# Multi-scale pooling by tile and channel group instead of by block of tokens

## What was changed

Pooling is cut by tile and group instead of by block: a PSUM bank holds one group's 512 columns (256 for the context). Every block of the tile, and the neighbouring block on each side, meets all columns that it reaches, up to 144, in one matmul, cut into two or three pieces where some of the columns have already been written. The two constants `BDG` and `BOF` become one, `BDW`. A latent tile and group takes 8 or 9 matmuls, a context group 3. VectorE copies a bank into one row of `H`. There are eight buffers `US` in place of six, and the planner's estimate for `bd` goes from 1.55 to 0.42 us.

```diff
-NUS = 6
+NUS = 8
...
+def band_blocks(ti):
+    own = blocks_of(ti)
+    return own if ti == CTX else [b for b in range(own[0] - 1, own[-1] + 2) if 0 <= b <= 15]
...
-        s["bd"] += [("bd", l, b) for b in q_blocks(l)]
+        s["bd"] += [("bd", l, ti, g) for ti in tiles_of(l) for g in range(4)]
...
-        return [("PE", ("bd", l, old if old in (15, 17) else old + 1))]
+        ti = tile_of_block(old)
+        return [("PE", ("bd", l, ti if old in (15, 17) or old % 4 < 3 else ti + 1, 3))]
...
-US = {"PE": {... "bd": 1.55, ...
+US = {"PE": {... "bd": 0.42, ...
...
-                    b = u[2]
-                    lo, hi = (16, 17) if b >= 16 else (0, 15)
-                    blocks = q_blocks(l)
-                    e.wait_ge(dve["U"], NTH[("U", l, min(b + 1, hi))])
...
-                    var = 0 if b == lo else (2 if b == hi else 1)
-                    for g in range(4):
-                        gs = slice(g * 128, (g + 1) * 128)
-                        mm = e.matmul(ps[0][:, gs], US[blocks.index(b) % NUS][:, gs], BDG[:, g * 3 + var, :], start=True, stop=False)
-                        if b > lo:
-                            mm = e.matmul(ps[0][:, g * 128:g * 128 + 8], US[blocks.index(b - 1) % NUS][:, gs], BOF[:, g * 2, :], start=False, stop=b == hi)
-                        if b < hi:
-                            mm = e.matmul(ps[0][:, g * 128 + 120:g * 128 + 128], US[blocks.index(b + 1) % NUS][:, gs], BOF[:, g * 2 + 1, :],
-                                          start=False, stop=True)
+                    ti, g = u[2:]
+                    t0, n, s = span(ti)
+                    own, around = blocks_of(ti), band_blocks(ti)
+                    lo, hi = (16, 17) if ti == CTX else (0, 15)
+                    if g == 0:
+                        e.wait_ge(dve["U"], NTH[("U", l, around[-1])])
+                        e.wait_ge(bdw_in, 16 * (l // 2 + 1))
+                    pieces, filled = [], [False] * n
+                    for b in own[0::2] + own[1::2] + [b for b in around if b not in own]:
+                        at = (b - own[0]) * 128 - 8
+                        for had, run in groupby(range(max(at, 0), min(at + 144, n)), lambda x: filled[x]):
+                            run = list(run)
+                            pieces.append((b, at, run[0], run[-1] + 1))
+                        a0, a1 = max(at, 0), min(at + 144, n)
+                        filled[a0:a1] = [True] * (a1 - a0)
+                    for b, at, a0, a1 in pieces:
+                        us = US[q_blocks(l).index(b) % NUS][:, g * 128:(g + 1) * 128]
+                        w0 = {lo: 144 - 8, hi: 280}.get(b, 0)
+                        mm = e.matmul(ps[0][:, a0:a1], us, BDW[:, g, w0 + a0 - at:w0 + a1 - at], start=(b, a0) == (pieces[0][0], pieces[0][2]), stop=(b, a0) == (pieces[-1][0], pieces[-1][2]))
                     mm.then_inc(pe["bd"], 1)
...
-                    e.tensor_copy(H[:, 0:4, b * 128:(b + 1) * 128], PS[PLAN.bank[u][0]].rearrange("p (g t) -> p g t", g=4)).then_inc(dve["bd"], 1)
+                    e.tensor_copy(H[:, g, t0:t0 + n], PS[PLAN.bank[u][0]][:, 0:n]).then_inc(dve["bd"], 1)
```

More of the change, by code:

```diff
@@ L3 @@
 from contextlib import ExitStack
+from itertools import groupby
 import concourse.bass as bass
@@ L404, in needs @@
         elif k == "bd":
-            out += [("DVE", ("U", l, min(u[2] + 1, 17 if u[2] >= 16 else 15))), ("POOL", ("consts", l))]
+            out += [("DVE", ("U", l, band_blocks(u[2])[-1])), ("POOL", ("consts", l))]
         elif k == "sc":
@@ L417, in needs @@
             b = blocks_of(u[2])[-1]
-            out += [("ACT", ("fold", l, 1, 3)), ("DVE", ("bd", l, b)), ("DVE", ("fi", l, b))]
+            out += [("ACT", ("fold", l, 1, 3)), ("DVE", ("bd", l, u[2], 3)), ("DVE", ("fi", l, b))]
         elif k == "Ag":
@@ L476, in needs @@
             if u[2] < 2 and l % 2 == 0:
-                out.append(("PE", ("bd", l, 15)))
+                out.append(("PE", ("bd", l, 3, 3)))
         elif k == "ab":
@@ L497, in needs @@
         elif k == "bd":
-            out.append(("PE", ("Q", l, tile_of_block(u[2]), 3)))
+            out.append(("PE", ("Q", l, u[2], 3)))
         elif k == "mk":
@@ L597, in rb_read_by @@
     return ("A",) + u[1:] if u[0] == "Ag" else u
-US = {"PE": {"s1": 1.73, "s2": 0.87, "mod": 0.95, "st": 0.5, "K": 1.73, "Q": 1.73, "rp": 0.25, "V": 2.1, "U": 1.73, "bd": 1.55, "sc": 0.45,
+US = {"PE": {"s1": 1.73, "s2": 0.87, "mod": 0.95, "st": 0.5, "K": 1.73, "Q": 1.73, "rp": 0.25, "V": 2.1, "U": 1.73, "bd": 0.42, "sc": 0.45,
              "pv": 0.8, "fold": 0.25, "O": 1.73, "Ag": 1.73, "A": 1.73, "B": 2.1, "S": 0.5, "C": 1.73},
@@ L816, in build @@
     id32 = din("id32", [128, 32])
-    bandsd = din("bands", [128, 12 * 128])
+    bandsd = din("bands", [128, 4 * 416])
     masksd = din("masks", [128, 2 * 128])
@@ L821, in build @@
     permd = din("permc", [128, 128])
-    bandod = din("bando", [128, 64])
     outT = nc.dram_tensor("outT", [D, S], F32, kind="ExternalOutput").ap()
@@ L889, in build @@
     DN = ae("DN", [128, 512], F32)
-    BDG = ae("BDG", [128, 12, 128], BF16)
-    BOF = ae("BOF", [128, 8, 8], BF16)
+    BDW = ae("BDW", [128, 4, 416], BF16)
     au = Area(ar0)
@@ L960, in build @@
         slab_in = [sem("slab_in%d" % i) for i in range(10)]
-        prm_in, msk_in, bdg_in, bof_in, pwf_in = [sem(n) for n in ("prm_in", "msk_in", "bdg_in", "bof_in", "pwf_in")]
+        prm_in, msk_in, bdw_in, pwf_in = [sem(n) for n in ("prm_in", "msk_in", "bdw_in", "pwf_in")]
         roc_in, ros_in = sem("roc_in"), sem("ros_in")
@@ L1069, in tensor_program @@
                 elif k == "bd":
-                    b = u[2]
-                    lo, hi = (16, 17) if b >= 16 else (0, 15)
-                    blocks = q_blocks(l)
-                    e.wait_ge(dve["U"], NTH[("U", l, min(b + 1, hi))])
-                    if u in (("bd", l, 16), ("bd", l, 0)):
-                        e.wait_ge(bdg_in, 16 * (l // 2 + 1))
-                        e.wait_ge(bof_in, 16 * (l // 2 + 1))
-                    var = 0 if b == lo else (2 if b == hi else 1)
-                    for g in range(4):
-                        gs = slice(g * 128, (g + 1) * 128)
-                        mm = e.matmul(ps[0][:, gs], US[blocks.index(b) % NUS][:, gs], BDG[:, g * 3 + var, :], start=True, stop=False)
-                        if b > lo:
-                            mm = e.matmul(ps[0][:, g * 128:g * 128 + 8], US[blocks.index(b - 1) % NUS][:, gs], BOF[:, g * 2, :], start=False, stop=b == hi)
-                        if b < hi:
-                            mm = e.matmul(ps[0][:, g * 128 + 120:g * 128 + 128], US[blocks.index(b + 1) % NUS][:, gs], BOF[:, g * 2 + 1, :],
-                                          start=False, stop=True)
+                    ti, g = u[2:]
@@ L1131, in tensor_program @@
                         e.wait_ge(act["fold"], NTH[("fold", l, 1, 3)])
-                        e.wait_ge(dve["bd"], NTH[("bd", l, (t0 + n) // 128 - 1)])
+                        e.wait_ge(dve["bd"], NTH[("bd", l, ti, 3)])
                         e.wait_ge(dve["fi"], NTH[("fi", l, (t0 + n) // 128 - 1)])
@@ L1319, in vector_program @@
                     if hc == 0 and i < 2 and l % 2 == 0:
-                        e.wait_ge(pe["bd"], NTH[("bd", l, 15)])
+                        e.wait_ge(pe["bd"], NTH[("bd", l, 3, 3)])
                     if hc == 0 and i < 2 and l > 0:
@@ L1413, in vector_program @@
                 elif k == "bd":
-                    b = u[2]
-                    e.wait_ge(pe["Q"], NTH[("Q", u[1], tile_of_block(b), 3)])
+                    l, ti, g = u[1:]
+                    t0, n, s = span(ti)
+                    e.wait_ge(pe["Q"], NTH[("Q", l, ti, 3)])
                     e.wait_ge(pe["bd"], NTH[u])
-                    e.tensor_copy(H[:, 0:4, b * 128:(b + 1) * 128], PS[PLAN.bank[u][0]].rearrange("p (g t) -> p g t", g=4)).then_inc(dve["bd"], 1)
+                    e.tensor_copy(H[:, g, t0:t0 + n], PS[PLAN.bank[u][0]][:, 0:n]).then_inc(dve["bd"], 1)
                 elif k == "mk":
@@ L1507, in gpsimd_program @@
                     e.dma_start(MSK[:, :, :], masksd.rearrange("p (a b) -> p a b", a=2)).then_inc(msk_in, 16)
-                    e.dma_start(BDG[:, :, :], bandsd.rearrange("p (a b) -> p a b", a=12)).then_inc(bdg_in, 16)
-                    e.dma_start(BOF[:, :, :], bandod.rearrange("p (a b) -> p a b", a=8)).then_inc(bof_in, 16)
+                    e.dma_start(BDW[:, :, :], bandsd.rearrange("p (a b) -> p a b", a=4)).then_inc(bdw_in, 16)
                 elif k == "taps":
@@ L1635, in _consts @@
         bands[g, 4] = blk(2, 1)
-    bando = np.stack([bands[:, 3, :, 0:8], bands[:, 4, :, 120:128]], axis=1)
     assert np.all(bands[:, 3, :, 8:] == 0) and np.all(bands[:, 4, :, :120] == 0)
-    bando = np.ascontiguousarray(bando.transpose(2, 0, 1, 3).reshape(128, 64))
-    bands = np.ascontiguousarray(bands[:, 0:3].reshape(12, 128, 128).transpose(1, 0, 2).reshape(128, 12 * 128))
```

(8 more changed lines are left out.)

## The computation

```python
px = hx @ w_in
u = px[..., :POOL_WIDTH]                      # 512 channels
...
for g, w in enumerate((2, 4, 8, 16)):         # multiscale_pool
    lo = clip(t - w // 2, 0, S)
    hi = clip(t + w - w // 2, 0, S)
    means.append((cs[hi, g] - cs[lo, g]) / (hi - lo))
d = pooled - u                                # per group of 128 channels
y_pool = einsum('bsgc,gcd->bsgd', d, pool_w) * pool_scale
y_attn = window_attention(q, k, v, kc, vc, sink)
out = concatenate([y_pool, y_attn]) @ w_out
```

## Where the time went without the edit

| | us |
|---|---|
| time before, median of 2 runs | 3127.58 (3126.15 to 3129.02) |
| the profiled execution's own time | 3125.45 |
| its span on the slowest core | 3123.7 |
| TensorE matmul busy | 2953.0 (95%) |
| VectorE busy | 2014.5 (64%) |
| ScalarE busy | 1193.1 (38%) |
| mean granted TensorE clock, by core | 0.981 to 0.987 of full speed |

### One profiled run, no edit

One profiled execution on the slowest core, in us unless ns is written; L12 is line 12 of the kernel. 1 busy time (PEld: TensorE's weight loads), 2 busy tenths in 40 slices (PEclk: granted clock), 3 DMA queues, 4 the chain that ended last, 5 costly groups with the idle time before them and its releaser, 6 DMA issues.

```text
span 3123.7 us, 53135 instructions; the slowest of 8 cores (3099.8 to 3123.7 us)
## 1 busy us (share of the span) xinstructions
PE 2953.0 (95%) x17932; PEld 1383.6 (44%) x17932; DVE 2014.5 (64%) x2992; ACT 1193.1 (38%) x1902; POOL 435.7 (14%) x394
## 2 busy tenths in 40 slices
PE   3899999999999999999999989999999999999997
PEld 2433455545544444555544333444444444444443
DVE  2755866666755668666669547665667557766568
ACT  3747511111554655111136457211126546411113
POOL 1302200000311303000013012100004011200003
PEclk9999999999999999999999999999999999999998
DMA  9590257311235654753312110476132485133112
GB/s 174 115 130 11 44 85 106 65 28 28 56 80 112 106 121 73 117 82 49 54 28 35 28 28 1 73 119 107 28 55 38 107 161 101 14 54 55 28 28 108
DMA packets 210978, 220.83 MB, mean 71 GB/s; under 512 B 13088, under 2 KB 183584, under 8 KB 210720
## 3 DMA queue, kind: packets, MB, share of 16 engines
q0 software_dynamic: 143136, 147.97, 32.0%
q1 hardware_dynamic: 67584, 69.47, 8.4%
HBM read 347.96 MB, written 17.40 MB: 117 GB/s over the span
## 4 chain that ended last, share of the span: by engine, by line
PE 83%; DMA 5%; DVE 5%; issue 3%; ACT 2%; SPq 1%; POOL 0%; DVEq 0%; ACTq 0%; POOLq 0%
PE ps L1020 29%; PE ps L1012 28%; PE ps L1144 6%; PE ps L1135 4%; PE ps L1154 4%; PE ps L1171 3%; PE ps L1046 2%; PE ps L1067 2%; PE ps L1103 2%; DMA g<-gscratch 2%; DMA wr<-w_mod 1%; PE ps L1118 1%; PE ps L1025 1%; DMA gscratch<-gst 1%; PE ps L1121 1%
## 5 line engine op out<-in xcount | busy, mean ns | idle before, releaser
L1020 PE MATMUL ps<-hid,wr 128*128 128x512 bf16 (+1 forms) x4608 | 978.1, 369 | 22.3 <-DVE hid L1323 16.6
L1012 PE MATMUL ps<-H,wr 128*128 128x512 bf16 (+1 forms) x4608 | 968.6, 368 | 0.5 <-ACT H L1234 0.5
L1329 DVE SCALAR_TENSOR_TENSOR X<-ps,MODV,X 128x512 f32<-128x512 f32 (+1 forms) x1152 | 798.5, 717 | 92.4 <-PE ps L1020 34.7
L1197 ACT ACTIVATE RB<-ps 128x512 f32<-128x512 f32 (+1 forms) x576 | 329.6, 573 | 1293.0 <-PE ps L1012 1255.8
L1323 DVE TENSOR_TENSOR hid<-RB 128x512 bf16<-128x512 f32 (+1 forms) x576 | 401.5, 700 | 536.2 <-ACT RB L1197 533.3
L1020 PEld LDWEIGHTS ps<-hid,wr 128*128 128x128 bf16 x4608 | 447.7, 98 | 513.5 <-issue 40.0
L1012 PEld LDWEIGHTS ps<-H,wr 128*128 128x128 bf16 x4608 | 449.6, 98 | 490.9 <-issue 6.2
L1522 POOL TENSOR_TENSOR HF<-HF 128x512 f32<-128x512 f32 (+1 forms) x152 | 198.5, 1306 | 488.3 <-ACT HF L1207 478.4
L1364 DVE SCALAR_TENSOR_TENSOR TMP<-X,AB,RST 128x512 f32<-128x512 f32 (+1 forms) x296 | 232.8, 817 | 38.9 <-ACT RST L1223 25.0
L1144 PE MATMUL ps<-H,wr 128*128 128x512 bf16 (+1 forms) x1152 | 243.7, 368 | 0.0
L1234 ACT ACTIVATE H<-TMP,AB 128x512 bf16<-128x512 f32 (+1 forms) x296 | 195.9, 688 | 71.7 <-DVE TMP L1364 71.2
(11 more groups left out here) (102 smaller groups left out, 1857.0 us busy)
## 6 DMA issues: line engine op xcount, KB each, us to landing
wr<-w POOLq DMA_DIRECT2D x64, 1024.0 KB, 10.6
wr<-w_mod POOLq DMA_DIRECT2D x48, 1024.0 KB, 9.5
g<-gscratch SPq DMA_DIRECT2D x256, 135.0 KB, 3.2
wh<-pw POOLq DMA_DIRECT2D x22, 512.0 KB, 6.8
X<-xT SPq DMA_DIRECT2D x4, 2048.0 KB, 11.1
wr<-pw POOLq DMA_DIRECT2D x8, 1024.0 KB, 9.1
gscratch<-gst SPq DMA_DIRECT2D x64, 128.0 KB, 2.0
outT<-outb SPq DMA_DIRECT2D x16, 512.0 KB, 2.9
```

The lines of the kernel that those rows point to most:

```text
L1012: mm = e.matmul(ps[0][:, 0:n], w[:, c, hc * 128:(hc + 1) * 128], H[:, c, t0:t0 + n], start=c == 0, stop=c == 7)
L1020: mm = e.matmul(ps[0][:, 0:n], w[:, c, oc * 128:(oc + 1) * 128], HID[i % 2][:, c, 0:n], start=c == 0, stop=c == 3)
L1197: e.activation(RB[r][:, 0:n], PS[PLAN.bank[u][0]][:, 0:n], AF.Relu).then_inc(act["s1"], 1)
L1329: e.scalar_tensor_tensor(x, PS[PLAN.bank[u][0]][:, 0:n], gate(l, 1, oc, s), x, ALU.mult, ALU.add).then_inc(dve["s2"], 1)
```

## Timing with the edit

The kernel needs nearly the same time, 0.36% more.

The kernel after takes 3137.22 us (median of 12 runs) beside 3126.15 us (11 runs) of the kernel before on the same chips. The ratio is 1.0036, 95% interval [1.0024, 1.0047]: 11 us slower. Every ratio in this text leaves out runs in which one die ran at a visibly lower clock; this is why a plain median can lie higher than its ratio says (without them the two medians are 3134.4 and 3124.9 us).

A forecast was written before the change was run, and what follows sets the result against it. The prediction took TensorE to bound the kernel. From 3127.6 us it subtracted 2 us of direct gain and 7 us for the shifted order, about 3118 us, range 3100 to 3135.

The forecast's parts named there:

- TensorE bounds the kernel where the change acts: In a stretch of the first mixer TensorE is busy 46.70 of 50 us at full clock; the other engines have slack.
- VectorE's copies of the pooling: VectorE's copies in the pooling were forecast to stay, 36 in place of 34.
- The direct gain is 2 us: Pooling matmuls on TensorE: 284 in place of 384, costing 12 us in place of about 14.
- The planner's price comes near the measured 14 us, so the order shifts and wins, and I add 7 us for it: Planner prices pooling at 15 us, formerly 53; the shifted whole order was to win 7 us of idle in the mixers.
- Strongest way to the other side: pooling bunches late, new waits on ScalarE's exponentials, 3141 us: Pooling waits for whole tiles, queues before the output projection, and the order opens waits on exponentials: 15 us, giving 3141.

## Afterwards

### Why the prediction was wrong

Main cause: the change made the planner lay out all work anew, and in the new order TensorE stands idle longer in the two mixers (25.5 and 27.2 us; 21.3 and 24.1 in the old kernel) and is longer at the halved clock there (31.9 and 26.7 us; 18.2 and 18.8). That outweighs the 2.5 us of TensorE's time that the new pooling matmuls save. It is shown by the old block-wise pooling matmuls put into exactly the order of the new kernel: still 1.0024 [1.0006, 1.0042] times the time of the old kernel, 7.5 us more, with the new kernel's idle time (25.4 and 25.0 us in the mixers), halved clock (30.7 and 24.5 us) and largest waits. In the second mixer, for example, TensorE waits 4.8 us for ScalarE's `H` and 3.2 us for VectorE's `hid` in both; in the old kernel the first is 0.5 us and the second does not occur. It is shown also by the old kernel planned anew with one price changed and no matmul touched: 1.0038 [1.0010, 1.0066]. Of the 0.36% the new order thus accounts for about 0.24, within these intervals.

"Order" here includes the place of the pooling, four units that wait for the projections of a whole tile. All four kernels with the new pooling, each in another order, are slower than the old one (1.0036 to 1.0084), so the late place of these units is likely a part of the cause; how large a part was not measured.

- "TensorE bounds the kernel where the change acts": right in so far as TensorE's idle and its clock are where the time went. VectorE's copies of the pooling stayed, as forecast, at 22.0 us (22.8 before).
- "The direct gain is 2 us": right in direction, a little small. The distances of the starts give 13.9 - 11.4 = 2.5 us. That such a gain reaches the end even in an unchanged order was taken for granted and is not shown: with 6.4 us of pooling matmuls left out in the old order the time was 0.9982 [0.9960, 1.0003] of the old one, about 5.6 us less, and the trace of that run has 6.1 us more idle.
- "The planner's price comes near the measured 14 us, so the order shifts and wins, and I add 7 us for it": this step failed, in sign. In place of a gain of 7 us the new order cost about 7.5 us, measured with the old pooling matmuls in it (interval 1.9 to 13.1 us). In the profiles of the two kernels idle grows by 9.8 us and the loss to the halved clock by 8.3. I took a truer price for a better order. Two things were wrong in it. First, for a list scheduler, which takes the first unit that is ready, a truer price need not give a faster order: planned at 0.42 us the old pooling was slower than planned at the wrong 1.55 us, and the new pooling planned at 1.46 us was slow too (1.0044). Second, the gain in the planner's own forecast was an artefact of the price. It ended the old order at 3167.3 us and the new one at 3153.8; but 17.9 us of the former come from pooling that isn't there on the chip. Played again with 0.42 us a unit, the old order ends at 3149.5 us, ahead of the new kernel's (3153.8), of the two planned at exchanged prices (3160.6 and 3161.6; measured 1.0038 and 1.0044) and of the one with the new pooling set into the old order (3166.8; measured 1.0084). Only the order for six buffers (3150.1; measured 1.0068) breaks this row, and its time has the widest interval. The planner also knows nothing of the clock, so what the halved clock costs is in none of its sums. That its forecasts at one price foretell the time is argued from these few orders and not shown.
- "Strongest way to the other side: pooling bunches late, new waits on ScalarE's exponentials, 3141 us": the time is about what happened (1.0036 x 3127.58 = 3138.8 us), the mechanism only in part. Scores waiting for the exponentials took 7.3 us in the first 360 us (mean of six cores), 4.3 before; but in the second mixer they took 9.3 us, 11.3 before. In sum that is 1 us more, while idle in the mixers grew by 7.3 us: the new waits of the second mixer are those for the inputs of the MLP's matmuls (4.8 and 3.2 us), which the prediction did not have. The bunching showed by itself when the new pooling was set into the old order, behind the last block of each tile: 1.0084, with 8.7 us of waits of the pooling for VectorE between 66 and 260 us, 3.5 in the old kernel on the same core. I had priced that outcome but put it outside the range.

What stays open: why the old order is better than all the others tried here. That its single pooling units, ready early and one bank each, fill the waits of the attention fits the timelines; but no run moved only those units.

### What to carry to other kernels

When the order of work comes from a scheduler, a change of one unit changes all of it, and the reordering (here about +7.5 us, measured with the old matmuls) can outweigh the direct gain (here -2.5 us). Compare two orders at one price list before believing a forecast, and hold the order fixed to measure the change by itself: the old code in the new order and the new code in the old one. Before batching small units that are ready early and need one bank each, look for the waits that they may fill. And take one execution's split of the span for no more than it is: the remainder here moved by some 3 us with no matmul taken out.

### What the runs showed of the hardware

A wait of TensorE can cost more than its length. Four microseconds more idle in the first mixer (21.3 and 25.5 us) went with 14 us more at the halved clock (18.2 and 31.9 us), 1.2 in place of 2.4 GHz, in which a pair of score matmuls took 0.61 us in place of 0.39. The relation is loose: with the new pooling planned at 1.46 us the first mixer had 25.3 us idle and only 22.2 us at the halved clock, and with six buffers the second mixer had more idle than in the old kernel (25.8 and 24.1 us) and less time at the halved clock (16.5 and 18.8 us). In the stretches shown the halved clock comes after the waits; that the waits cause it was not tried by itself. The Trainium skill, TensorE: Matmul & The Clock Gate, "A second HAM failure mode: psum-queue depth-cycling", tells of a like case in a kernel that cycles through PSUM banks: short idles between groups of matmuls make the clock swing between its two levels, and the throughput pays although the median matmul is at the full clock. The traces here agree, with a granted 0.72 in the stretch with the two waits of 2.7 us and 1.00 in the next.
